# Gathers and dot products of the first expert table started beside the products for q, up to four groups ahead of the sums

**Profile.** The page is one execution under the profiler, slowest core; times in us unless marked ns, Lnnn a source line. Parts: engine busy times, 40 slices in busy tenths (PEclk is TensorE's granted clock), DMA queues, the critical chain, the costliest instruction groups (busy, mean ns, idle before and its releaser), DMA issues.

```text
span 3469.1 us, 41660 instructions
## 1 busy us (share of the span) xinstructions
PE 3057.2 (88%) x16774; PEld 2350.4 (68%) x16774; DVE 2068.8 (60%) x3247; ACT 1020.1 (29%) x1924; POOL 1267.0 (37%) x1169
## 2 busy tenths in 40 slices
PE   7999999987787787777887878898888999999999
PEld 6788899986333333333333335788888988999998
DVE  1798746455677767645454454666667755566563
ACT  1001234442111111120000002444444543555553
POOL 0543232123555555545555553222222322221121
PEclk9999999998999889988898889999999999999999
DMA  4343344446999999989999996222222234444434
GB/s 163 137 155 137 140 182 183 158 146 267 408 421 421 421 421 418 418 352 423 421 421 422 421 421 267 98 98 98 98 98 98 105 114 171 159 162 165 160 146 146
DMA packets 118847, 837.89 MB, mean 242 GB/s; under 512 B 12928, under 2 KB 14976, under 8 KB 17920
## 3 DMA queue, kind: packets, MB, share of 16 engines
q0 software_dynamic: 73728, 536.90, 37.5%
q1 hardware_dynamic: 40320, 287.33, 22.2%
q10 hardware_dynamic: 4608, 10.99, 0.9%
HBM read 833.08 MB, written 2.10 MB: 241 GB/s over the span
## 4 chain that ended last, share of the span: by engine, by line
PE 61%; DMA 22%; DVE 8%; POOL 4%; ACT 3%; issue 2%; ACTq 0%; DVEq 0%; POOLq 0%
PE ps L718 61%; DMA float_at<-v_tab,float_at 21%; DVE float_at L1842 2%; POOL float_at L2551 1%; DVE float32r_at L1818 1%; DVE float_at L2299 1%; DVE float_at L2415 1%; DVE float_at L2355 1%; POOL float_at L2562 1%; POOL float32r_at L2495 1%; ACT float32r_at L1312 1%; DMA float_at<-x 0%; DVE float_at L2217 0%; DVE float_at L2282 0%; POOL float_at L2583 0%
## 5 line engine op out<-in xcount | busy, mean ns | idle before, releaser
L718 PE MATMUL ps<-float_at 128*128 128x512 f32 (+6 forms) x6612 | 1811.7, 441 | 353.4 <-DMA float_at<-v_tab,float_at 249.7
L718 PEld LDWEIGHTS ps<-float_at 128*128 128x128 f32 (+2 forms) x6612 | 1104.8, 196 | 1021.7 <-issue 625.1
L718 PE MATMUL ps<-float32r_at 128*128 128x256 f32 (+1 forms) x9952 | 1325.3, 292 | 18.9 <-POOL float32r_at L2495 8.9
L718 PEld LDWEIGHTS ps<-float32r_at 128*128 128x128 f32 x9952 | 1250.6, 193 | 51.3 <-issue 27.9
L2217 DVE CUSTOM_DVE_ANT_0 float_at<-float_at 128x2048 f32<-128x2048 f32 x256 | 583.6, 2291 | 392.5 <-DMA float_at<-u_tab,float_at 386.3
L1818 DVE TENSOR_TENSOR float32r_at<-float_at,float32r_at 128x512 fp32r<-128x512 f32 x629 | 532.7, 879 | 437.1 <-ACT float32r_at L1312 436.6
L2482 POOL TENSOR_TENSOR float32r_at<-float_at,float32r_at 128x512 fp32r<-128x512 f32 x223 | 299.2, 1344 | 1114.4 <-ACT float32r_at L1312 1114.4
L1312 ACT ACTIVATE float32r_at<-float_at 128x512 fp32r<-128x512 f32 x852 | 481.7, 620 | 252.4 <-PE ps L718 248.0
L2562 POOL DMA_INDIRECT float_at<-v_tab,float_at x256 | 377.7, 1476 | 479.8 <-PE ps L718 461.0
L2551 POOL DMA_INDIRECT float_at<-u_tab,float_at x256 | 334.7, 1308 | 113.2 <-issue 76.4
L1842 DVE SCALAR_TENSOR_TENSOR float_at<-float_at 128x256 f32<-128x256 f32 (+4 forms) x574 | 275.9, 542 | 13.2 <-POOL float_at L2583 11.6
(11 more groups left out here) (221 smaller groups left out, 1235.7 us busy)
## 6 DMA issues: line engine op xcount, KB each, us to landing
float_at<-weights SPq DMA_DIRECT2D x272, 1024.0 KB, 4.8
float_at<-u_tab,float_at POOLq DMA_INDIRECT x256, 12.7
float_at<-v_tab,float_at POOLq DMA_INDIRECT x256, 12.4
float_at<-x ACTq DMA_DIRECT2D x2, 1024.0 KB, 16.9
float_at<-bcT ACTq DMA_DIRECT2D x8, 256.0 KB, 4.3
float_at<-x ACTq DMA_DIRECT2D x1, 2048.0 KB, 11.9
float_at<-rel_rev ACTq DMA_DIRECT2D x1, 2048.0 KB, 10.7
out<-float_at SPq DMA_DIRECT2D x8, 256.0 KB, 2.5
```

The costliest lines, as they stand in the source:

```text
L718: return te.matmul(out_, lhsT, rhs, start=start, stop=stop, skip_group_check=True)
```

**Old kernel.**

- median of 3 runs: 3473.89 us (3469.59 to 4279.57)
- the profiled execution: 3470.45 us, its span 3469.1 us, mean granted TensorE clock 0.945
- busy in the span: TensorE 3057.2 us, VectorE 2068.8, ScalarE 1020.1, GpSimd 1267.0
- indirect DMA queue: 536.90 MB in 73728 packets
- chain that ended last: TensorE 61%, DMA 22%, VectorE 8%, GpSimd 4%, ScalarE 3%

**Reference program.**

```python
def peer(h, w_q, sub_keys, u_tab, v_tab):
    bsz, seq, d = h.shape
    tokens = h.reshape(bsz * seq // PEER_TOKEN_BLOCK, PEER_TOKEN_BLOCK, d)

    def block(xb):
        q = (xb @ w_q).reshape(PEER_TOKEN_BLOCK, PEER_HEADS, 2, PEER_HALF)
        s = jnp.einsum('thcd,hcnd->thcn', q, sub_keys).astype(jnp.float32)
        s_top, i_top = lax.top_k(s, PEER_TOPK)
        cand = s_top[:, :, 0, :, None] + s_top[:, :, 1, None, :]
        cand_idx = i_top[:, :, 0, :, None] * PEER_KEYS + i_top[:, :, 1, None, :]
        ...
        best, pos = lax.top_k(cand, PEER_TOPK)
        expert = jnp.take_along_axis(cand_idx, pos, axis=-1)
        gates = jax.nn.softmax(best, axis=-1).astype(xb.dtype)
        u_sel = u_tab[expert]
        v_sel = v_tab[expert]
        act = jax.nn.gelu(jnp.einsum('td,thkd->thk', xb, u_sel))
        return jnp.einsum('thk,thkd->td', gates * act, v_sel)

    out = lax.map(block, tokens)
    return out.reshape(bsz, seq, d)
...
def first_block(...):
    ...
        x = x + merged @ w_out[l]
        h = rmsnorm(x, norm_ffn[l])
        x = x + peer(h, peer_w_q[l], peer_sub_keys[l], peer_u[l], peer_v[l])
    return rmsnorm(x, norm_final)
...
def reference(...):
    x = first_block(...)
    return second_block(x, ...)
```

**Change tried.** Three groups of the first table (12 rows) and the gathers of a fourth are put between the products for q, with the first two heads' ranking ahead of them. From there the first table stands four groups ahead of the sums, then three from group 16 on, two from group 32 and one from group 48: `U_GROUPS[n]` lists the groups whose gathers and dots stand at group n, and it is empty at groups 16, 32, 48 and 63. The coefficients' product gets a function of its own. The buffers stay four for each table. A cut that only ends an else branch on ScalarE, as the one on TensorE does, is left out.

```diff
@@ -189,16 +189,35 @@
 BRANCH_DUE, BRANCH_REST = plan_branches()
 
 
+
+
+EARLY_ROWS = 12
+LEAD = [4 if n < 16 else 3 if n < 32 else 2 if n < 48 else 1 for n in range(64)]
+U_GROUPS = [[k for k in range(n + (LEAD[n - 1] if n else 4), min(64, n + 1 + LEAD[n]))] for n in range(64)]
+
+
 def plan_routing():
 
-    steps = [("route", 0, 0, j) for j in range(4)] + [("tokens", 0, 0, j) for j in range(8)]
-    steps += [("route", t, h, j) for t in range(2) for h in range(8) for j in range(4) if (t, h) != (0, 0)]
-    due, groups = {}, []
-    for i in range(17, 256, 18):
-        n, s = FIRST["w_q"] + i // 16, i % 16
-        if steps and not (steps[0][0] == "route" and steps[0][3] == 0 and n < FIRST["w_q"] + 2 * steps[0][2] + 2):
-            due[n, s] = steps.pop(0)
-    assert not any(s[0] == "tokens" for s in steps)
+    due = {}
+
+    def put(i, *step):
+        while (FIRST["w_q"] + i // 16, i % 16) in due:
+            i += 1
+        due[FIRST["w_q"] + i // 16, i % 16] = step
+
+    for j, i in enumerate((38, 50, 60, 76)):
+        put(i, "route", 0, 0, j)
+    for j, i in enumerate((100, 105, 113, 136)):
+        put(i, "route", 0, 1, j)
+    for j, i in enumerate((44, 54, 64, 73, 150, 170, 190, 210)):
+        put(i, "tokens", 0, 0, j)
+    for k in range(4):
+        put(88 + 2 * k, "fetch", 0, 0, k)
+    for k in range(EARLY_ROWS):
+        put(130 + 10 * k, "dot", 0, 0, k)
+        put(133 + 10 * k, "fetch", 0, 0, k + 4)
+    steps = [("route", t, h, j) for t in range(2) for h in range(8) for j in range(4) if t or h > 1]
+    groups = []
     for n in range(64):
         if n == 32:
             steps += [("tile", 0, 0, j) for j in range(13)]
...
@@ -993,7 +1012,7 @@
                 routing(t, h, j)
             elif kind == "tokens":
                 tokens(j)
-            else:
+            elif kind == "tile":
                 finish_tile(t, j)
 
         def route_tick(n, s):
...
@@ -1013,6 +1032,7 @@
                         te.wait_ge(peer_copied, 4)
                     else:
                         te.wait_ge(htok_copied, 8)
+                        te.wait_ge(acc_free_act, FREED[PAIR["w_q"] + 7])
                 te.wait_ge(v_rows[i], 16 * (n + 1))
                 te.wait_ge(diag_done, n + 1)
                 for b in range(4):
...
@@ -1562,8 +1582,6 @@
             se.wait_ge(coef_done, n + 1)
             if n >= 2:
                 se.wait_ge(v_summed, 4 * (n - 1))
-            else:
-                se.wait_ge(gemm_done, DONE_AT[FIRST["a_in"] - 1])
             for i in range(GRP):
                 k = g * GRP + i
                 last = se.activation(diag[:, n % 2, i, :], ident, ACT.Copy, scale=coef[t][:, k:k + 1])
...
@@ -1573,16 +1591,20 @@
             se.activation(qT[:, 2 * i:2 * i + 2, :], acc, ACT.Copy).then_inc(acc_free_act, 1)
 
         linear(FIRST["w_q"], PAIR["w_q"], 16, 16, evac_q, route_tick)
-        coefficients(0)
+        for n in range(EARLY_ROWS // GRP):
+            coefficients(n)
         for n in range(NGROUP):
             t, g = group_of(n)
             for step in ROUTE_GROUP[n]:
                 peer_step(*step)
-            if n + 1 < NGROUP:
-                coefficients(n + 1)
             if n == 0:
                 diagonals(0)
-            if n + 1 < NGROUP:
+            ahead = n + 1 < NGROUP and (n == 0 or U_GROUPS[n] != [n + 1])
+            if ahead:
+                diagonals(n + 1)
+            for k in [3] * (n == 0) + U_GROUPS[n]:
+                coefficients(k)
+            if n + 1 < NGROUP and not ahead:
                 diagonals(n + 1)
             if g == NGROUP // 2 - 1:
                 if t == 0:
...
@@ -2202,33 +2224,44 @@
                 routing(t, h, j)
             elif kind == "tile":
                 finish_tile(t, j)
+            elif kind == "dot":
+                u_dot(j // GRP, j % GRP)
 
         def route_tick(n, s):
             if (n, s) in ROUTE_DUE:
                 peer_step(*ROUTE_DUE[n, s])
 
-        def u_dots(n):
+        def u_dot(n, i):
             t, g = group_of(n)
-            if n == 0:
-                ve.wait_ge(htok_copied, 8)
-            for i in range(GRP):
-                k = g * GRP + i
-                ve.wait_ge(u_rows[i], 16 * (n + 1))
-                ve.tensor_tensor_reduce(out=u_buf[i], in0=u_buf[i], in1=h_tok[:, t, :], scale=1.0, scalar=0.0,
-                                        op0=ALU.mult, op1=ALU.add,
-                                        accum_out=dots[t][:, k:k + 1]).then_inc(u_dotted, 1)
+            k = g * GRP + i
+            if k == 0:
+                ve.wait_ge(htok_copied, 4 * t + 4)
+            ve.wait_ge(u_rows[i], 16 * (n + 1))
+            ve.tensor_tensor_reduce(out=u_buf[i], in0=u_buf[i], in1=h_tok[:, t, :], scale=1.0, scalar=0.0,
+                                    op0=ALU.mult, op1=ALU.add,
+                                    accum_out=dots[t][:, k:k + 1]).then_inc(u_dotted, 1)
+
+        def coefficients(n):
+            t, g = group_of(n)
             ks = slice(g * GRP, (g + 1) * GRP)
             ve.wait_ge(coef_gelu, n + 1)
             ve.wait_ge(route_done, 8 * t + g // 4 + 1)
             ve.tensor_tensor(coef[t][:, ks], coef[t][:, ks], route[t][:, ks], ALU.mult).then_inc(coef_done, 1)
 
         linear(FIRST["w_q"], PAIR["w_q"], 16, 16, None, route_tick)
-        u_dots(0)
+        for n in range(EARLY_ROWS // GRP):
+            coefficients(n)
         for n in range(NGROUP):
-            for step in ROUTE_GROUP[n]:
-                peer_step(*step)
-            if n + 1 < NGROUP:
-                u_dots(n + 1)
+            if n:
+                for step in ROUTE_GROUP[n]:
+                    peer_step(*step)
+            for k in [3] * (n == 0) + U_GROUPS[n]:
+                for i in range(GRP):
+                    u_dot(k, i)
+                coefficients(k)
+            if n == 0:
+                for step in ROUTE_GROUP[n]:
+                    peer_step(*step)
         for j in range(9):
             finish_tile(1, j)
         for g in (0, 2):
...
@@ -2541,15 +2574,15 @@
         rms(1)
 
 
-        def u_gathers(n):
+        def u_gather(n, i):
             t, g = group_of(n)
-            ge.wait_ge(expert_done, 8 * t + g // 4 + 1)
-            for i in range(GRP):
-                k = g * GRP + i
-                if n:
-                    ge.wait_ge(u_dotted, 4 * (n - 1) + i + 1)
-                ge.indirect_dma_start(out=u_buf[i], out_offset=None, in_=u_tab, in_offset=bass.IndirectOffsetOnAxis(
-                    ap=expert[t][:, k:k + 1], axis=0)).then_inc(u_rows[i], 16)
+            k = g * GRP + i
+            if i == 0:
+                ge.wait_ge(expert_done, 8 * t + g // 4 + 1)
+            if n:
+                ge.wait_ge(u_dotted, 4 * (n - 1) + i + 1)
+            ge.indirect_dma_start(out=u_buf[i], out_offset=None, in_=u_tab, in_offset=bass.IndirectOffsetOnAxis(
+                ap=expert[t][:, k:k + 1], axis=0)).then_inc(u_rows[i], 16)
 
         def v_gathers(n):
             t, g = group_of(n)
...
@@ -2562,11 +2595,16 @@
                 ge.indirect_dma_start(out=v_buf[i], out_offset=None, in_=v_tab, in_offset=bass.IndirectOffsetOnAxis(
                     ap=expert[t][:, k:k + 1], axis=0)).then_inc(v_rows[i], 16)
 
-        ticks(FIRST["w_q"], 16)
-        u_gathers(0)
+        def fetch_tick(n, s):
+            if (n, s) in ROUTE_DUE and ROUTE_DUE[n, s][0] == "fetch":
+                row = ROUTE_DUE[n, s][3]
+                u_gather(row // GRP, row % GRP)
+
+        ticks(FIRST["w_q"], 16, fetch_tick)
         for n in range(NGROUP):
-            if n + 1 < NGROUP:
-                u_gathers(n + 1)
+            for k in U_GROUPS[n]:
+                for i in range(GRP):
+                    u_gather(k, i)
             v_gathers(n)
         cols = slice(P, 2 * P)
         for g in (1, 3):
```

**Estimate beforehand.** From 835 to about 2132 us the prediction took gathers to bound the kernel. Savings of 16 and 5 us less losses of 5 and 4 gave 12 us off 3473.9, or 3462 us, range 3444 to 3479 us.

**After the run.** The kernel needs nearly the same time, 0.43% more.

The changed kernel takes 3487.06 us (median of 6 runs, 3482.44 to 3490.48) where the kernel before takes 3472.03 us beside it: a ratio of 1.0043, interval 1.0032 to 1.0054, some 15 us slower. (A disturbed run of 4279.57 us stands in that median of before, but not in the ratio.) The profiled execution took 3490.45 us, its span is 3489.1 us, 20.0 us more than the span before.

What follows compares the result with a forecast made beforehand.

Steps and rivals of the forecast that it cites:

- the 19.9 us of its transfers: In the gather-bound stage: four rows of each table, at 2.49 us a row of both tables, take 19.9 us a group.
- Three groups without the first table, 5.2 us saved on each: At the lead's steps: TensorE bounds three groups of sums at 14.7 us instead of 19.9, together 16 us saved.
- 5 us given back where the first tile ends, by the shorter lead: Around 1515 to 1570 us: of 11 us lost while VectorE finishes the first tile, 5 us are regained as the lead falls.
- 5 us lost before the first sums, by four more dots ahead of the second table's first gather: Between the last product for q and the second table's first gather: four more dots (9.2 us), counted as 5 us lost.
- 4 us lost in the products for q: Second half of the products for q: VectorE, nearly full, holds up the weight splits for some 4 us.
- the way to slower, 20 to 25 us of them: Products for q: dots wait for late rows, splits behind them starve TensorE, adding 20 to 25 us: 3482 us; no chance given.

**Why the prediction was wrong.**

Forecast was 3462 us (3444 to 3479), 12 us less than before; measured were 3487.06 us, 15 us more. The main cause was not in the sum. Of the terms that were, the largest came out and the smaller ones were off by up to 5 us each.

- **The main cause, left out.** The step that failed is that a group with gathers of both tables goes on taking the 19.9 us of its transfers. The prediction looked at where the lead takes a gather away, and had no term for the order of the steps left behind. Each group of sums has two steps of the heads' ranking put beside it. Filling the products for q anew takes eight of these steps there for five, and that shifts the rest by one, so that each head's scores are ranked in the very group in which TensorE takes them. That closes a loop: sums, scores, copy, ranking (3.5 us), dots, four gathers of the first table, and behind them the gathers of the second, 41.5 us for two groups where the transfers need 39.8. Without group 17, which has no gather of the first table, the groups from 2 to 28 took 20.9 us on average; with it, all of them took 558.9 us for 537.0. Put into the kernel before alone, the shift made it 16.7 us slower (3486.86 for 3470.13 us); undone alone in the changed kernel, it left 3465.98 us, 4 us faster than before.
- **Why it costs time at all.** GpSimd issues a group's four gathers of the first table ahead of those of the second, and the former wait for the dots, whose end frees their buffers. With that order turned, and the scores still ranked in their own group, the kernel took 3450.23 us, 24.6 us less than before beside it: the late dots cost time through GpSimd's order.
- **Three groups without the first table, 5.2 us saved on each.** Right for the groups themselves: 17, 33 and 49 follow the one before at 14.2, 14.7 and 13.7 us, where about 20 us are usual. Not all of it stays: group 50, right behind one of them, took 23.6 us for 20.2.
- **5 us given back where the first tile ends, by the shorter lead.** Mostly not so. The group that stalls took 28.3 us, before 28.4: there the dots stand behind VectorE's steps for the tile, and GpSimd waits 15.0 us for one, as before. The lead of two groups doesn't help, since the buffers are four and, by the code, each gather waits for the dot that frees its buffer, ahead of the second table's gathers. With the second table's gathers put first, that wait is gone and the group took 20.6 us.
- **5 us lost before the first sums, by four more dots ahead of the second table's first gather.** Too much, and partly by luck: that gather came 13.1 us later (848.27 for 835.22 us), but the sums only 1 us (855.92 for 854.86). Before, the sums waited not for the gather but for their coefficients, which stood behind the ranking of the second head and the next group's dots.
- **4 us lost in the products for q, and the way to slower, 20 to 25 us of them.** The products end some 1 us later (832.54 for 831.67 us). The time named for that way, 3482 us, came near; its mechanism was not what happened.

The lead and the early dots are thus worth little in GpSimd's old order: with the scores ranked a group later again they gain 4 us. What is not told apart is some 3 us of the 15 that lie behind the sums, within the spread of the runs.

**What to carry to other kernels.**

When a plan deals out steps over slots, a change in how many fit ahead of a loop shifts the phase of all that follow: list which steps share a turn before and after, and look for a producer and its consumer that were a turn apart and no longer are. A lead in groups gave no slack here while the buffers stayed as many and their refill stood first; what counts is which wait stands in front of the transfer that the bottleneck needs, and in an engine that works in order that transfer belongs ahead of the ones with time to spare. A pace only 4% slower, on a resource that was full, is found by comparing the start of the same group in both traces, not by the share of busy time.

**What the runs showed of the hardware.**

An issue of an indirect gather on GpSimd takes 0.94 us, but mostly 1.91 to 2.24 us beside VectorE's dots. In one turn of the changed kernel the issues start at 1026.23, 1028.77 and 1030.99 us, and VectorE's dots at 1023.17, 1025.37, 1027.58 and 1029.80, 2.20 to 2.22 us apart. Each of these issues ends (1028.47, 1030.68, 1032.89) 0.8 us after the dot that ran as it began (1027.66, 1029.87, 1032.09), close to the time that an issue takes alone. With the fourth, the four took 8.2 us (1026.23 to 1034.44), while four in a stretch without dots start 1.24 us apart, 5.0 us in all (857.88 to 862.85). So the late dots delayed the gathers twice, by their end and by running on beside the issues; the share of the second was not measured by itself. Slow issues are not new in the changed kernel. Between 880 and 1410 us an issue took 1.29 us on average for the first table and 1.50 for the second before, and 1.70 and 0.94 after: they moved to the first table's gathers, which stand ahead of the second's. The Trainium skill, "SBUF — State Buffer", section "SBUF: two separate sides", says that VectorE and GpSimd share a pair of ports, held for a whole instruction by a VectorE operation in a 2-port mode, or by one with two SBUF inputs against a GpSimd operation that reads SBUF. The trace fits the second case, in that an issue lasts until the running dot has ended and 0.8 us more, that the dots read two tiles, and that the gathers take their row numbers from one. No run here tests which rule it is.
